# Start-up loads on two queues, a weight split ahead of the halo splits, and six more small matmuls

**Profiler page.** One profiled execution on the slowest core, in us unless ns is written; L12 is line 12 of the kernel. 1 busy time (PEld: TensorE's weight loads), 2 busy tenths in 40 slices (PEclk: granted clock), 3 DMA queues, 4 the chain that ended last, 5 costly groups with the idle time before them and its releaser, 6 DMA issues.

```text
span 327.5 us, 4089 instructions; the slowest of 8 cores (321.1 to 327.5 us)
## 1 busy us (share of the span) xinstructions
PE 304.6 (93%) x1609; PEld 253.5 (77%) x1609; DVE 204.1 (62%) x250; ACT 169.1 (52%) x257; POOL 14.6 (4%) x33
## 2 busy tenths in 40 slices
PE   7599989799996989899999999999999999999990
PEld 4497656666996877898888888888888888888880
DVE  0857344869488887567776666666666666666335
ACT  3766253576864743476554555555555555542322
POOL 1122111110000000000000000000000000000001
PEclk9979999799997999999999999999999999999997
DMA  6999899988003990615665444545444544520003
GB/s 171 278 307 298 267 331 324 343 239 309 20 0 103 351 350 32 252 69 192 238 254 195 180 177 180 191 184 186 176 190 179 190 187 190 193 66 0 0 2 128
DMA packets 15061, 61.58 MB, mean 188 GB/s; under 512 B 2193, under 2 KB 2577, under 8 KB 12226
## 3 DMA queue, kind: packets, MB, share of 16 engines
q1 hardware_dynamic: 15042, 61.32, 54.6%
HBM read 60.27 MB, written 1.05 MB: 187 GB/s over the span
## 4 chain that ended last, share of the span: by engine, by line
PE 73%; DVE 10%; DMA 8%; ACT 5%; issue 2%; SPq 1%; POOL 1%; DVEq 0%; ACTq 0%
PE ps L985 23%; PE ps L987 12%; PE ps L250 10%; PE ps L251 10%; PE ps L252 10%; DMA w_raw<-in_wz 6%; PE ps L931 4%; PE ps L965 2%; DMA x_ext<-in_x_ext 2%; DVE wo_lo L246 2%; ACT wo_hi L469 1%; DVE w_lo L246 1%; PE ps L973 1%; ACT junk L437 1%; ACT mean L483 1%
## 5 line engine op out<-in xcount | busy, mean ns | idle before, releaser
L246 DVE TENSOR_TENSOR w_lo<-w_raw,w_hi 128x1024 fp32r<-128x1024 f32 (+1 forms) x56 | 92.0, 1643 | 50.3 <-ACT w_hi L539 29.8
L985 PE MATMUL ps<-xf,w_hi 128*128 128x512 f32 x320 | 113.8, 398 | 0.0
L987 PE MATMUL ps<-xf,w_lo 128*128 128x256 f32 x320 | 89.8, 281 | 0.0
L985 PEld LDWEIGHTS ps<-xf,w_hi 128*128 128x128 f32 x320 | 60.1, 188 | 14.7
L987 PEld LDWEIGHTS ps<-xf,w_lo 128*128 128x128 f32 x320 | 60.4, 189 | 0.8
L531 ACT ACTIVATE w_hi<-w_raw 128x2048 fp32r<-128x2048 f32 x22 | 41.9, 1903 | 1.7 <-DMA w_raw<-in_w 1.7
L622 ACT ACTIVATE g<-ps 128x256 f32<-128x256 f32 x44 | 16.3, 375 | 49.9 <-PE ps L987 48.4
L250 PE MATMUL ps<-xT_hi,w_hi 128*128 128x290 f32 (+2 forms) x96 | 32.3, 336 | 5.8 <-DVE w_lo L246 3.7
L251 PE MATMUL ps<-w_lo,h_hi 128*128 128x512 f32 x88 | 34.5, 392 | 0.0
L250 PE MATMUL ps<-w_hi,h_hi 128*128 128x512 f32 x88 | 34.5, 392 | 0.0
L252 PE MATMUL ps<-w_hi,h_lo 128*128 128x512 f32 x88 | 34.2, 389 | 0.0
(11 more groups left out here) (122 smaller groups left out, 384.6 us busy)
## 6 DMA issues: line engine op xcount, KB each, us to landing
w_raw<-in_w SPq DMA_DIRECT2D x22, 1024.0 KB, 5.7
w_raw<-in_w SPq DMA_DIRECT2D x22, 512.0 KB, 3.3
xfold<-in_x_fold SPq DMA_DIRECT2D x8, 1024.0 KB, 15.1
w_raw<-in_wz SPq DMA_DIRECT2D x12, 512.0 KB, 12.5
wo_raw<-in_wo SPq DMA_DIRECT2D x8, 512.0 KB, 14.8
x_ext<-in_x_ext SPq DMA_DIRECT2D x2, 512.0 KB, 5.6
wfour_raw<-in_wfour SPq DMA_DIRECT2D x2, 512.0 KB, 13.3
xm<-in_x_own SPq DMA_DIRECT2D x1, 1024.0 KB, 9.0
```

What stands on the lines that cost most here:

```text
L246: return nc.vector.tensor_tensor(out, whole, hi.bitcast(F32), ALU.subtract)
L985: nc.tensor.matmul(out.rearrange("p n q t -> p (n q t)"), hi[:, k, :], xf[:, k, :, :, :].rearrange("p n q t -> p (n q t)"), start=(k == 0) ...
L987: ins = nc.tensor.matmul(out[:, :, 0, :], lo[:, k, :], xf[:, k, :, 0, :], start=False, stop=(k == KT - 1))
```

**Old kernel.**

| what | value |
|---|---|
| median of 3 runs | 327.86 us |
| time of the profiled execution | 329.26 us |
| its span, slowest of 8 cores | 327.5 us |
| spans of the other cores | 321.1 to 325.7 us |
| TensorE busy | 304.6 us (93%) |
| VectorE busy | 204.1 us (62%) |
| ScalarE busy | 169.1 us (52%) |
| mean granted TensorE clock of this core | 0.979 |
| loads | 60.27 MB read |

**Task.**

```python
xn = rmsnorm(x, g_mix)
z = xn @ w_in                     # gates, conv input, Fourier input, pool input
y_a = short_gated_conv(b, c, h)   # width 3
y_b = fourier_mix(u_f)            # real part of a 2-D FFT over sequence and head, then w_fourier
y_c = multiscale_pool(u_p)        # windows 2, 4, 8, 16, then w_pool and scale
x = x + concatenate([y_a, y_b, y_c]) @ w_out
x = x + swiglu(rmsnorm(x, g_ffn), w1, w3, w2)
return rmsnorm(x, g_final)
```

**Modification.** The second halo tile, the norm row and the identity are issued by ScalarE's queue, ahead of its first work; SyncE's queue issues the first and the third halo tile and then the weights. ScalarE and VectorE split the first weight tile ahead of all halo tiles instead of after the first. TensorE runs six more matmuls of zeros between the norm row's matmuls and the first transposes.

```diff
         ext_load(0)
-        sp.dma_start(g_row[:, :], t["g_mix"]).then_inc(g_ld, 16)
-        sp.dma_start(ident[:, :], t["ident"]).then_inc(ident_ld, 16)
-        for e in range(1, ET):
-            ext_load(e)
+        ext_load(2)
         w_load(0)
...
+        act.dma_start(x_ext[:, 1, 0:D], t["x_ext"][P:2 * P, :]).then_inc(ext_ld[1], 16)
+        act.dma_start(g_row[:, :], t["g_mix"]).then_inc(g_ld, 16)
+        act.dma_start(ident[:, :], t["ident"]).then_inc(ident_ld, 16)
         act.wait_ge(feps, 1)
         nc.scalar.activation(first[:, :], x_ext[:, 0, D:D + 1], ACT.Square)
         for e in range(ET):
             act.wait_ge(ext_ld[e], 16)
             square(e, x_ext[0:EROWS[e], e, :], ss_e[0:EROWS[e], e:e + 1])
-        ext_hi(0)
         w_split(0)
-        for e in range(1, ET):
+        for e in range(ET):
             ext_hi(e)
...
         for e in range(ET):
             ext_norm(e)
-        ext_lo(0)
         w_split(0)
-        for e in range(1, ET):
+        for e in range(ET):
             ext_lo(e)
...
         ins.then_inc(g_mm, 1)
+        for _ in range(6):
+            nc.tensor.matmul(ps[:, ZB + 3, 0:P], zeros[:, :], zeros[:, :], start=True, stop=True)
         pe.wait_ge(ident_ld, 16)
         ext_turn(0)
         ext_turn(1)
```

**Effect.** The kernel now needs 0.67% more time.

| | before | after |
|---|---|---|
| median, us (8 runs each) | 328.06 | 330.52 |
| profiled execution, us | 329.26 | 330.77 |
| its span, slowest core, us | 327.5 (core 7) | 328.9 (core 6) |
| norm row's matmuls start, by core, us | 4.04 to 4.80 | 5.57 to 8.47 |
| first projection starts, mean of 8 cores, us | 17.19 | 19.69 |

The ratio is 1.0067, 95% interval 1.0047 to 1.0088: the kernel became slower. A ratio and its interval are worked out from the single executions, so they are not exactly the quotient of the two medians.

What follows compares the result with a forecast made beforehand. It took the first 17 us, up to the first projection, as bound by arrivals and VectorE. Gains of 0.5 and 0.4 us made 0.9, of which 0.6 passes: 327.86 - 0.6 = 327.3 us, range 325.8 to 328.8.

Steps and rivals of the forecast that it cites:

- The second tile's load starts 1.3 us earlier ... I count 0.5: Before the first projection: VectorE's scaling stops waiting for the second halo tile, which shares transfers with the first; 0.5 us won.
- the 0.76 us that the sum had to give: At VectorE's scaling of the halo tiles: the most the vanished wait for the second tile could win, 10.63 - 9.87.
- The norm row alone as the culprit: Start-up: norm row 2 us later behind second tile, transposes and loads delayed, 329.8 us; slower by over 0.5% given 0.11.
- The six matmuls, counted as 0.4 us won by the clock.: TensorE before the first projection: keeping the clock up could gain its first twelve matmuls 1.3 us; 0.4 counted.
- only swaps two VectorE steps: VectorE's start-up splits: putting the weight split ahead of the halo splits merely exchanges two steps of 1.2 us.
- "The transfers are nearly saturated", so 0.6 of 0.9 us pass to the end.: Loads after the start, a transfer chain from 39.63 to 57.67: free share 0.75 us, so 0.6 us of gain passes.

**Why the prediction was wrong.**

The prediction was 327.3 us, a small gain; measured were 330.52 us against 328.06, ratio 1.0067 (1.0047 to 1.0088).

**The main cause: moving the second halo tile, the norm row and the identity to a second queue.** With only that move made in the kernel before, it took 345.53 us against 341.63 beside it, ratio 1.0108 (1.0079 to 1.0137); with only that move taken out of the changed kernel the ratio to before was 1.0038 (1.0009 to 1.0066). All four kernels of the experiments that use the second queue had 1.0075 to 1.0108, the two that do not 1.0003 and 1.0038. On the slowest core of each trace (7 before, 6 in the changed kernel), the first halo tile, the norm row and the second tile reached the engines at 5.26, 4.77 and 8.81 us with one queue. With two queues they reached them at 7.79, 7.86 and 8.85: the two large tiles, issued together, came together, the first 2.5 us later, the second no earlier, and the norm row 3.1 us later. On the mean of the eight cores the first tile came 2.5 us later, the norm row 2.7 us later and the second tile 0.4 us earlier. The first projection then started at 19.69 us instead of 17.19 on the mean of the cores.

The Trainium skill, "DMA: Bandwidth & Descriptors", section "Issuing engines are not separate DMA queues", says that copies started by different engines run on the same 16 DMA engines and interleave. Its section "Queues, rings and completion order" has each DMA engine take turns between the queues that have work. The traces agree that transfers of both queues run side by side and slow each other; how uneven the shares can be is told at the end. Landing times on core 0 of the changed kernel (operands, queue, count, size, us from issue to landing):

```profile
x_ext<-in_x_ext ACTq DMA_DIRECT2D x1, 512.0 KB, 7.5
x_ext<-in_x_ext SPq DMA_DIRECT2D x1, 512.0 KB, 7.1
```

and with the norm row issued ahead of the second tile:

```profile
x_ext<-in_x_ext SPq DMA_DIRECT2D x1, 512.0 KB, 4.4
x_ext<-in_x_ext ACTq DMA_DIRECT2D x1, 512.0 KB, 9.9
```

Which tile is late depends on the order, but one always is. That it is sharing, and not a slow ScalarE queue, is shown by holding back the other queue's weights: on the same queue and in the same place the second tile was then squared at 7.38 to 8.73 us instead of 10.54 to 11.75, no later than on the one queue of the kernel before (8.14 to 9.62).

Point by point:

- *"The second tile's load starts 1.3 us earlier ... I count 0.5"*, a gain of 0.5 us at the start. This is the step that failed. The second tile's own part came near what was counted, 0.4 us earlier on the mean of the cores. But of the 0.76 us that the sum had to give, it took only 0.26 off for the sharing with the first tile and for the norm row's place behind the second. The norm row, which VectorE's first scaling waits for, was 2.7 us later on the mean (3.1 on the slowest cores), and the first tile 2.5 us later, so the projection started 2.50 us later instead of 0.5 earlier. Windows of the kernel before had the warning (stretch, length, busy us and count of PE, PEld, DVE, ACT and POOL, granted clock, DMA share, GB/s):

```profile
4.00:8.00 4.00, 3.34 (x5) 1.16 (x4) 0.00 (x0) 1.15 (x2) 0.55 (x1) 1.00 1.01 214
8.00:12.00 4.00, 2.52 (x10) 1.61 (x9) 2.65 (x3) 2.20 (x5) 1.10 (x2) 1.00 1.01 312
```

The transfers were fully busy (share 1.01) in 4 to 12 us, so nothing could be moved forward without moving something else back.
- *The norm row alone as the culprit*, the way to the other side that the prediction named (2 us late, 329.8 us). It came close in size, 2.7 us on the mean and 330.52, and was given a chance of 0.11. But the row's place is not the whole of it, so this nearness is partly luck: with the row issued first its matmuls started at 4.04 or 4.05 us on every core, and the kernel still took 344.51 against 341.63 us, ratio 1.0083.
- *The six matmuls, counted as 0.4 us won by the clock.* Added alone to the kernel before they gained nothing: 342.11 against 341.63 us, ratio 1.0003 (0.9982 to 1.0025); a cost of about 0.4 us is more likely than none. The clock stayed low where the projection starts (granted 0.52 and 0.51 on the slowest core), and in the kernel before it was already at 1.00 there on three of eight cores, which had nothing to gain. In the changed kernel they do stand on the chain, for 2.86 us, since the norm row's matmuls ahead of them end so late. Still, leaving them out of it kept 1.0075 (1.0053 to 1.0097).
- *The weight split ahead of the halo splits "only swaps two VectorE steps".* With the loads back on one queue, the swap made the third tile's transposes wait 1.79 us for the first halo split on the slowest core. With the loads moved, the new order shows no loss: loads and order together had 1.0075, the loads alone 1.0108. With the loads in the old place, order and six matmuls together had 1.0038, the six alone 1.0003, with intervals that overlap, and up to the start of SwiGLU the profiled execution showed no loss (98.4 against 98.3 us on the six cores whose clock was at the upper level until then). What the order costs by itself stays open.
- *"The transfers are nearly saturated", so 0.6 of 0.9 us pass to the end.* For a late start this did not hold: on the mean of the eight cores the projection started 2.50 us later and the span was 2.68 us longer, so all of it passed. A late first projection lets the fourth weight load start late (25.81 instead of 22.18 us on the slowest cores), and the transfers fall to a busy share of 0.32 in 24 to 28 us where it was 1.05 (0.45 against 0.97 on the mean of the cores). By 60 us the mean core had moved 16.8 MB instead of 17.4; my estimate from this and the 334 GB/s that the kernel before reached in 45 to 60 us is about 2 us of transfer time. At the start of SwiGLU, near 100 us, the delay was 2.63 us. That this path carries the whole difference was read from the traces and not tested by an experiment.

**What to carry to other kernels.**

While the transfers were saturated, the order on one queue was what put the urgent loads first. The second queue added next to nothing: by 12 us the mean core had moved 2.8 MB instead of 2.7. It let loads that nobody needed yet run beside the urgent ones. Before moving a load to another queue, write down everything that will be in flight beside it and which of these is waited for first; the smallest load on the longest chain (here 4 KB) can be the dear one. A delay at the start is paid through the loads that it keeps from being issued, so look at the transfers' share just after it. That the transfers are saturated there limits what an early start can win, and does not make a late start free.

**What the hardware showed that I had not expected.**

Two 512 KB loads issued within 0.01 us of each other on two queues landed within half a microsecond of each other, on every core. With the norm row and the identity ahead of it, the second tile, issued only 1 us later, landed 9.9 us after its issue on core 0, against 4.4 us for the first (8.9 to 10.0 and 3.4 to 4.9 on the eight cores). It was by no means an even half. Up to 11.6 us that core moved 183 x 4 + 218 x 4 + 311 x 2 + 325 x 1.6 = 2,750 KB by its windows' GB/s, and the second queue's three loads were about 580 KB of it.

The granted clock fell although TensorE had been busy for most of the time: in the changed kernel it was busy all of 8 to 17 us at 1.00, then for 1.40 of 3.00 us in 17 to 20, and the 13 matmuls that follow the projection's first took 0.25 us each by the chain of waits (granted clock 0.60 in 20 to 24 us), against 0.14 after them. Before, 10 did.
